# Weight tiles loaded one behind each half unit, and the recurrence's keys and values loaded from ScalarE

**Profiler page.** The page is one execution under the profiler, slowest core; times in us unless marked ns, Lnnn a source line. Parts: engine busy times, 40 slices in busy tenths (PEclk is TensorE's granted clock), DMA queues, the critical chain, the costliest instruction groups (busy, mean ns, idle before and its releaser), DMA issues. The chain is left out here.

```text
span 1175.2 us, 21086 instructions; the slowest of 8 cores (1152.2 to 1175.2 us)
## 1 busy us (share of the span) xinstructions
PE 1093.6 (93%) x7678; PEld 870.9 (74%) x7678; DVE 743.9 (63%) x2207; ACT 569.0 (48%) x1403; POOL 101.2 (9%) x105
## 2 busy tenths in 40 slices
PE   2899799799899999999999979989999989999997
PEld 1688677688777788777877858866588847888883
DVE  6887786587878777898678775474455335352221
ACT  4766744567563576575365645334432334454001
POOL 0111200001110001110010101000000021000000
PEclk9999899899999999999999989998999988999999
DMA  8886668745843754772653486474565244444810
GB/s 260 243 241 173 216 178 224 222 147 144 263 152 115 244 152 124 229 233 52 239 172 111 131 265 193 131 244 115 164 197 153 95 160 160 137 139 139 286 36 36
DMA packets 182262, 203.22 MB, mean 173 GB/s; under 512 B 57872, under 2 KB 140560, under 8 KB 182160
## 3 DMA queue, kind: packets, MB, share of 16 engines
q1 hardware_dynamic: 182160, 201.88, 56.2%
HBM read 155.45 MB, written 46.40 MB: 172 GB/s over the span
## 5 line engine op out<-in xcount | busy, mean ns | idle before, releaser
L826 PE MATMUL proj<-kept_h_high,kept_w_split 128*128 128x512 f32 x688 | 233.9, 405 | 0.1
L829 PE MATMUL proj<-kept_w_split,kept_h_high 128*128 128x512 f32 x512 | 180.2, 418 | 14.3 <-DVE kept_SH L1596 7.2
L787 PE MATMUL proj<-kept_xr,kept_w_whole 128*128 128x256 f32 (+1 forms) x768 | 181.2, 388 | 0.0
L787 PEld LDWEIGHTS proj<-kept_xr,kept_w_whole 128*128 128x128 f32 x768 | 144.3, 193 | 19.5
L826 PEld LDWEIGHTS proj<-kept_h_high,kept_w_split 128*128 128x128 f32 x688 | 131.2, 191 | 31.4 <-issue 3.4
L1487 DVE SCALAR_TENSOR_TENSOR states_cv<-states_craw,kept_cols,states_cv 128x256 f32<-128x256 f32 x288 | 122.1, 490 | 33.1 <-ACT states_cv L1175 33.1
L826 PE MATMUL proj<-kept_h_low,kept_w_split 128*128 128x512 f32 x344 | 136.0, 395 | 0.0
L829 PEld LDWEIGHTS proj<-kept_w_split,kept_h_high 128*128 128x128 f32 x512 | 101.4, 198 | 38.3 <-issue 8.6
L1825 POOL TENSOR_TENSOR states_cv<-states_cv,states_craw 128x512 f32<-128x512 f32 x48 | 65.7, 1369 | 644.6 <-ACT states_craw L1183 644.6
L829 PE MATMUL proj<-kept_w_split,kept_h_low 128*128 128x512 f32 x256 | 104.3, 407 | 0.0
L826 PEld LDWEIGHTS proj<-kept_h_low,kept_w_split 128*128 128x128 f32 x344 | 65.8, 191 | 11.7
(11 more groups left out here) (293 smaller groups left out, 1852.5 us busy)
## 6 DMA issues: line engine op xcount, KB each, us to landing
kept_w_split<-split_scratch SPq DMA_DIRECT2D x42, 1024.0 KB, 8.6
kept_w_whole<-w_tiles SPq DMA_DIRECT2D x84, 512.0 KB, 4.9
kept_w_exact<-w_tiles SPq DMA_DIRECT2D x38, 512.0 KB, 8.2
split_scratch<-kept_w_split SPq DMA_DIRECT2D x14, 1024.0 KB, 9.9
kv_scratch<-states_cv SPq DMA_DIRECT2D x48, 256.0 KB, 5.4
kept_xr<-x_turned SPq DMA_DIRECT2D x16, 512.0 KB, 7.2
blocks_scratch<-windows_ak SPq DMA_DIRECT2D x16, 512.0 KB, 4.7
windows_vin<-kv_scratch SPq DMA_DIRECT2D x16, 512.0 KB, 6.5
```

The costliest lines, as they stand in the source:

```text
L787: x = mm(p.result(u)[:, 0:cols.stop - cols.start], w[:, at, k, :], h[:, k, cols], start=(k == 0), stop=(k == KT - 1))
L826: x = mm(p.result(u)[:, 0:cols.stop - cols.start], w[:, s, k, :], h[:, k, cols], start=start, stop=stop)
L829: x = mm(p.result(u)[:], h[:, k, at:at + P], w[:, s:s + 4, k, :], start=start, stop=stop)
```

**Old kernel.**

| what | value |
|---|---|
| time, median of 3 runs | 1191.24 us (1189.24 to 1192.41) |
| span of the profiled execution | 1175.2 us on core 3, the slowest; 1152.2 us on core 6, the fastest |
| PE busy | 1093.6 us, 93% of the span |
| DVE, ACT, POOL busy | 63%, 48%, 9% |
| 1 MB split weight loads | 42, median 8.6 us from issue to landing |
| 512 KB whole weight loads | 84, median 4.9 us |
| key loads, 256 KB | 16, median 5.4 us (2.8 to 15.6) |
| value loads, 512 KB | 16, median 6.5 us |
| chain that ended last | PE 15%, DVE 2%, DMA 1% of the span; the rest is not attributed |

**Reference program.**

```python
h = rmsnorm(x, norm_w[l])
proj = einsum('bsd,dc->bsc', h, w_in[l])
y_a = a_b * causal_dwconv(a_c * a_x, conv_a[l]) * silu(a_z)          # then @ w_out_a
o_b = hgrn2_chunked(qb, kb, vb, log_f)                               # gated recurrence, 4 heads of 128; norm, silu(b_z), @ w_out_b
qkv = silu(causal_dwconv(concatenate([c_q, c_k, c_v], -1), conv_c[l]))
# gated delta rule, 8 value heads, per chunk: solve (I + m) [u, w] = [v, k exp(g)], then
e = u - w @ state
o = q_inter @ state + aqk @ e
state = exp(g_last) * state + k_state.T @ e                          # norm, silu(c_z), @ w_out_c
merged = gates[0] * y_a + gates[1] * y_b + gates[2] * y_c
out = rmsnorm(x + merged @ w_o, final_norm_w)
```

**Change tried.**

- Weight tiles: before, after every unit all tiles whose place in the ring was free were asked for, except that tiles with an entry in `held` waited for a given half unit of a block. Now at most one tile is asked for after each half of a large unit, and `held` is gone; the catch-up calls at the end of a block and at the start of the own stage are gone as well. The four tiles of "i" now come ahead of the last convolution tile in the order of loading, not behind it.
- `keys_in` and `values_in` are now in ScalarE's program, with the same waits, and go through ScalarE's queue. For the first window of a block `values_in` stands at step 8 of its window and not at step 6.

```diff
     def __init__(self, dm):
         self.dm = dm
         self.list, self.loads, self.last_use, self.no, self.slots = [], [], [], {}, []
-        self.phase_end, self.block_end, self.held = [], [], {}
+        self.phase_end, self.block_end = [], []
         for b in range(dm.blocks):
             if b == 0:
                 self.add("sum", (0,))
...
             f = i = None
             for t in range(dm.kv):
                 self.add("kv", (b, t), [dm.tile["c_k"] + t])
-                if t == dm.kv - 1:
+                if t == dm.kv - 2:
                     i = self.load([dm.tile["b_i"] + j for j in range(4)])
-                    self.held.update({n: (b, 24) for n in range(i, i + 4)})
                     if b == 0:
                         self.with_values = range(i, i + 4)
                 if t == AHEAD - 1:
                     f = self.load([dm.tile["b_f"] + j for j in range(4)])
-                    if b > 0:
-                        self.held.update({n: (b, 4) for n in range(f + 2, f + 4)})
                 if t == 1 and b > 0:
                     self.add("hs", (at - 1,))
                 if t in (2, 4, 6):
...
         self.units, self.loaded, self.split, self.lowered, self.stored = units, 0, 0, 0, 0
         self.gap, self.loaded_at = 0, []
 
-    def load_free(self, plan, done, now=(BLK, 0)):
-
-        us = self.units
-        while self.loaded < len(us.loads) and us.held.get(self.loaded, (0, 0)) <= now and (self.loaded < SLOTS or us.last_use[us.load_before(self.loaded)] < done):
+    def load_free(self, plan, done, most=None):
+
+        us, upto = self.units, len(self.units.loads) if most is None else self.loaded + most
+        while self.loaded < min(upto, len(us.loads)) and (self.loaded < SLOTS or us.last_use[us.load_before(self.loaded)] < done):
             if self.loaded >= SLOTS:
                 self.store_some(plan, us.load_before(self.loaded) + 1)
             plan.do("sp", "weights", self.loaded)
...
     if 0 <= v + 1 < dm.win:
         if (v + 1) % 4 == 0:
             put(3, "dve", "sums_spread", (v + 1) // 4)
-        put(5, "sp", "keys_in", v + 1)
+        put(5, "act", "keys_in", v + 1)
         put(7, "pe", "turn_k", v + 1)
         put(7, "act", "norms", v + 1)
         put(8, "dve", "scales", v + 1)
     if ahead:
         put(7, "act", "small_turn", v)
     if 0 <= w + 1 < dm.win:
-        put(6, "sp", "values_in", w + 1)
+        put(8 if (w + 1) % 4 == 0 else 6, "act", "values_in", w + 1)
     return at
 
 
...
         p.wait_taken(sp, U.no["i", w])
         sp.dma_start(D["own_h"][2, w - dm.first_own], B["vh"][:]).then_inc(S["v_out"], 16)
 
-    def wait_stored(w, tiles):
-
-        for i in range(CONVED):
-            sp.wait_ge(S["kv_out"][i], 16 * len(range(i, KV * (w // 4) + tiles, CONVED)))
-
-    def keys_in(w):
-        wait_stored(w, Q)
-        if w >= 2:
-            sp.wait_ge(S["kS"], 2 * (w - 1))
-        sp.dma_start(B["kin"][:, w % 2, :, :], D["kv"][0:Q, :, cut(w)].rearrange("t p n -> p t n")).then_inc(S["k_in"][w % 2], 16)
-
-    def values_in(w):
-        wait_stored(w, KV)
-        if w >= 1:
-            sp.wait_ge(S["tv"], 2 * w)
-        sp.dma_start(B["vin"][:], D["kv"][Q:KV, :, cut(w)].rearrange("t p n -> p t n")).then_inc(S["v_in"], 16)
-
     def blocks_out(v):
         sp.wait_ge(S["blocks"], v + 1)
         if v > 0:
...
             act.wait_ge(S["oW"], v - 1 - dm.first_own)
         fn(four(B["dec"], g), G[g][:], ACT.Exp).then_inc(S["dexp"], 1)
 
+    def wait_stored(w, tiles):
+
+        for i in range(CONVED):
+            act.wait_ge(S["kv_out"][i], 16 * len(range(i, KV * (w // 4) + tiles, CONVED)))
+
+    def keys_in(w):
+        wait_stored(w, Q)
+        if w >= 2:
+            act.wait_ge(S["kS"], 2 * (w - 1))
+        act.dma_start(B["kin"][:, w % 2, :, :], D["kv"][0:Q, :, cut(w)].rearrange("t p n -> p t n")).then_inc(S["k_in"][w % 2], 16)
+
+    def values_in(w):
+        wait_stored(w, KV)
+        if w >= 1:
+            act.wait_ge(S["tv"], 2 * w)
+        act.dma_start(B["vin"][:], D["kv"][Q:KV, :, cut(w)].rearrange("t p n -> p t n")).then_inc(S["v_in"], 16)
+
     def take_v(w):
         if w > 0:
             act.wait_ge(S["solved"], 2 * w)
...
                     plan.do(*step)
                 fall_due(gap)
                 gap += 1
+                ring.load_free(plan, u + part, 1)
         else:
             plan.do("pe", kind, u, *args)
             finish_unit(plan, due, units, u, gap - 1, dm)
-        if u + 1 < end:
-            ring.load_free(plan, u + 1, (block, gap))
     for g in sorted(due):
         fall_due(g)
     for g in sorted(windows):
...
         if k > 0:
             do("dve", "add_square", 0, k)
     do("dve", "bounds_begin")
-    ring.load_free(plan, 0, (0, 0))
+    ring.load_free(plan, 0)
     do("sp", "clear_inverses")
     gaps = 2 * (dm.kv + 8)
     windows, extra = place_windows(dm, gaps // 2, (-2, -1), gaps // 4), {}
...
                     do("dve", "split_h_low", 0, k - 1)
             do("dve", "split_h_low", 0, dm.kt - 1)
             do("act", "decay_rates")
-        run_units(plan, ring, units, dm, begin, units.block_end[b], of_block(windows), of_block(extra), b)
-        if b + 1 < dm.blocks:
-            ring.load_free(plan, units.block_end[b], (b + 1, 0))
+        run_units(plan, ring, units, dm, begin, units.block_end[b], of_block(windows), of_block(extra))
         begin = units.block_end[b]
     for engine in ("act", "dve", "pool"):
         do(engine, "states_over")
...
     first, end = units.phase_end[0], units.phase_end[1]
     big = sum(2 for u in range(first, end))
     windows = place_windows(dm, 0, range(dm.win - 4, dm.win + 1), big // 4)
-    ring.load_free(plan, first)
     run_units(plan, ring, units, dm, first, end, windows, {})
     plan.do("sp", "end_own")
     return plan
```

More of the change, by code:

```diff
@@ L753, in loads @@
     return dict(constants=constants, clear_inverses=clear_inverses, rows_in=rows_in, weights=weights, store_split=store_split,
-                store_forget=store_forget, store_key=store_key, store_value=store_value, keys_in=keys_in, values_in=values_in,
+                store_forget=store_forget, store_key=store_key, store_value=store_value,
                 store_kv=store_kv, blocks_out=blocks_out, small_in=small_in, small_out=small_out, turned_in=turned_in, inverse_in=inverse_in, store_z=store_z, store_ya=store_ya,
@@ L1090, in activations @@
 def activations(p, act):
-    nc, dm, B, S, U, K = p.nc, p.dm, p.buf, p.sem, p.units, p.bank
+    nc, dm, B, S, U, K, D = p.nc, p.dm, p.buf, p.sem, p.units, p.bank, p.dram
     V, Q, H, KT, KV = dm.vh, dm.qh, dm.hh, dm.kt, dm.kv
+    cut = lambda w: slice(w * P, (w + 1) * P)
     fn, eps = nc.scalar.activation, B["eps"][:, 0:1]
@@ L1376, in take_ac @@
         fn(B["ac"][:], p.result(u)[:, 0:HALO + dm.own], ACT.Copy).then_inc(free(u), 1)
-    return dict(w_high=w_high, take_ba=take_ba, softmax_exp=softmax_exp, softmax=softmax, decay_rates=decay_rates, square_h=square_h, rstd=rstd, split_h=split_h, take_kv=take_kv, first_tap=first_tap, sigmoid_kv=sigmoid_kv, sigmoid=sigmoid,
+    return dict(w_high=w_high, keys_in=keys_in, values_in=values_in, take_ba=take_ba, softmax_exp=softmax_exp, softmax=softmax, decay_rates=decay_rates, square_h=square_h, rstd=rstd, split_h=split_h, take_kv=take_kv, first_tap=first_tap, sigmoid_kv=sigmoid_kv, sigmoid=sigmoid,
                 decay_exp=decay_exp, decay_log=decay_log, decay_cols=decay_cols, sums_high=sums_high, take_forget=take_forget, forget_exp=forget_exp, forget_log=forget_log, forget_key=forget_key,
@@ L2461, in run_end, with run_units @@
         run_phase([(p, plan)], (end_loads, end_products, end_activations, end_vectors, end_pools))
-def run_units(plan, ring, units, dm, first, end, windows, extra, block=BLK):
+def run_units(plan, ring, units, dm, first, end, windows, extra):
     due, gap = {}, 0
```

**Forecast.** TensorE was taken to bound the kernel. Perhaps 17 us of core 3's key waits would go and about 2 us come back: 15 us off 1191 us, so 1176 us, with a range of 1164 to 1192 us.

**After the run.** New time over old: 1.0162, so slower.

The changed kernel is slower. Two executions took 1204.64 and 1213.88 us, against 1188.47 to 1192.41 us for four executions of the kernel before: a ratio of 1.0162, with a 95% interval of 1.012 to 1.0204. Two more executions took 1283 and 1287 us; in them the four cores of one die ran at a granted clock of 0.85 to 0.87, and they are left out of the ratio. Run once more on another chip, the same kernel stood at 1.0139 times the kernel before (1.0059 to 1.022). The forecast was 1176 us, with a range up to 1192 us: the time moved the other way.

The account below looks back on a forecast made before the run.

Parts of the forecast that it names:

- The bound: Where the change acts, TensorE bounds the kernel, busy 93% of the span; only what ends one of its waits pays.
- The step that failed: Key loads in ScalarE's queue have no weight tile ahead; of 23.0 us key waits on core 3, perhaps 17 us go.
- contention and later evictions: Cost of ScalarE issuing the key and value loads: about 2 us of the gain come back.
- ScalarE has time to spare: ScalarE, 48% busy, issues 32 transfers; its waits for stored keys and values should be short, as SyncE's 0.6 and 0.9 us.
- The spreading of the weights: Bursts of four 1 MB tiles spread over four half units; weights stay ahead, about five half units for the last convolution tile.
- the splitting changes nothing: In block 0 four value tiles are split one unit earlier; TensorE already waits 7.1 us for such tiles: no change.
- The way to slower: At each block's first values, late stores block ScalarE, delaying evictions: some 7 us per block, 1200 us; chance of slower 0.10.
- the gain of 15 us: Net gain forecast for the whole kernel of 1191 us: perhaps 17 us off core 3's key waits, about 2 us back.

**Why the prediction was wrong.**

**The bound was right.** TensorE bounds the kernel, and its longest wait, for the keys of the recurrence, was the place where this change could act. It did act there, in the other direction: the wait grew from 13.7 to 31.8 us in the mean of the cores, and all waits of TensorE from 69.8 to 84.5 us.

**The step that failed** was that a queue of their own takes the weight tiles out of the keys' way. The forecast was a fall of 17 us on the slowest core, with 2 us given back by contention and later evictions; the key waits there were 23.0 us before and 39.7 us after. The main cause of the slowdown is the move of the key loads to ScalarE. With the key loads alone put back with SyncE, the key waits fell from 31.8 to 3.5 us and all waits of TensorE from 84.5 to 71.2 us. Two things come together in that move, the shared transfer engines and a late issue, and neither makes the loss alone.

**The transfer engines are shared.** Weight tiles and keys go through the same 16 transfer engines whichever queue they are in. With the new weight loading, at most one tile asked for after each half unit, and the keys in SyncE's queue, 1.5 to 2 MB of weight tiles were asked for between the issue and the landing of such a key load, and it still landed 10.3 us after the release of the buffer, which is when TensorE's product has read the old keys. In ScalarE's queue, asked for as early and with 1.5 MB asked for behind it, it landed after 13.7 us, and TensorE's key waits were 15.3 us; with SyncE made to wait for the same release before it went on, as before the change, they were 14.7 us. With SyncE held back until the keys had landed, the landing came after 9.8 us and the key waits were 3.2 us. In the changed kernel, between issue and landing of one such load of 256 KB, SyncE's queue moved 2.98 MB, in 859 packets, mostly of 4 KB, while the keys and values moved 0.69 MB in packets of some 500 bytes. The Trainium skill, page "DMA: Bandwidth & Descriptors", section "Queues, rings and completion order", says that each transfer engine takes turns between the queues that have work, a packet at a time. The trace shows that both queues moved bytes in the same 10.5 us; in what turns was not read from it. The same page's "Rules for kernel authors" says that issuing from more engines does not help bandwidth. The traces agree in that there was no idle share to win: before the change SyncE's queue alone filled 99.8% of the engines' time between issue and landing of the same load on the same core, and after it the two queues filled 78.8% and 22.0% of it.

**The moment of issue was overlooked, and it carries the larger part.** The prediction counted that ScalarE has time to spare, not where in its program the load stands: behind the take of a unit's result. It asks 5.1 us after the buffer is free, where SyncE asked 0.1 us after it, and in these 5.1 us SyncE, no longer held there, asks for another 1 MB of weight tiles. Asked for at once, still in ScalarE's queue, the key waits were 15.3 us in place of 31.8 us, and all waits of TensorE 70.8 us in place of 84.5 us, which is what the kernel before has (69.8 us). Such a kernel, with SyncE held to the release as well, took 1.0037 times the time before (0.9913 to 1.0161), where the whole change on the same chip took 1.0139 times. So sharing alone lengthened the key waits but not, as far as these runs can tell, the kernel. Lateness alone did not do it either: with SyncE asking 3.8 us late the key waits stayed at 4.3 us, because the keys landed 10 us after the release either way, with no weight tile let ahead of them. How the loss would look with a late issue in ScalarE's queue and SyncE held back was not tried.

**The spreading of the weights was right for the keys, and gave nothing.** With the new weight loading alone, the waits for the keys fell from 13.7 to 5.4 us. A likely reason is that 2 MB in place of 4.5 MB had been asked for in the ten microseconds ahead of them. But the waits for split weight tiles rose from 8.0 to 19.3 us, and all waits of TensorE were 72.8 us against 69.8 us. The median spans of the two dies of four cores, 1159.9 and 1166.2 us against 1164.7 and 1162.5 us, show no gain, and the measured times, 1190.31 us (1171.10 to 1251.32) beside 1196.40 us (1187.35 to 1229.35), are too wide for one. The same held with SyncE kept back until the keys had landed: key waits 3.2 us, split-tile waits 19.7 us, all waits 72.1 us. Part of these waits, 6.2 us near the end of the states stage, stands in the changed kernel too and is told of below; why the rest came was not traced.

The keys alone moved to ScalarE, without the new weight loading, gave key waits of 24.0 us; the whole change has 31.8 us. The difference falls on three windows (the first, the second and the fifteenth: 7.6, 3.1 and 3.5 us in the mean of the cores, against 4.6, 0.9 and 0.9 us). The same three had 5.7, 0.6 and 2.0 us with the keys asked for at once and SyncE held to the release, and none with SyncE held to the landing. So what SyncE asks for beside the keys makes them wait there too.

**That the splitting changes nothing was a miss.** "No change" was forecast for having the value tiles split one unit earlier in the first block. There, some 140 us into the span, the wait for a split tile fell from 3.8 to 0.9 us in the mean of the cores. But near the end of the states stage a wait of 6.2 us for the split tile of one of the last convolution units is new, on every core. On the slowest core (VectorE makes the low part, L1512, which TensorE waits for):

```profile
724.33 1.45 DVE L1512 TENSOR_TENSOR kept_w_split<-kept_w_exact,kept_w_split 128x1024 fp32r<-128x1024 f32 x1 [1.98 <-ACT kept_w_split L1083]
```

```profile
725.93 0.76 PE L806 MATMUL proj<-kept_h_high,kept_w_split 128*128 128x512 f32 x1 [6.24 <-DVE kept_w_split L1512]
```

The load was in time, as the tile had landed at 704.9 us. ScalarE took its high part (L1083) only at 723.3 us, behind its steps for the unit before. So the prediction looked at when a tile is loaded and not at when it is split. All waits for split tiles grew from 8.0 to 11.9 us in the mean of the cores.

**The sum after the runs.** In the second run of the change the key waits are 30.8 us in the mean, 17.1 us more than before, and all waits of TensorE 85.6 us, 15.8 us more. The mean granted clock of the cores is 0.972 in place of 0.979, which over 1185 us is some 8 us by estimate: clock stretches at half rate, 1.2 GHz of 2.4, follow the waits. With all waits that makes 24 us; the median spans of the dies grew by 21.2 and 20.1 us. The 3 to 4 us by which the sum is too high were not traced.

**The way to slower was wrong too.** It was to be ScalarE held in its program by the stored values, with its evictions late, and a time of 1200 us. Its own terms, three blocks of 7 us each with the gain of 15 us halved, add up to 1204.5 us and not to 1200 us; that it lies near the measured time is luck, as the path was another. No wait of TensorE for an eviction of ScalarE is among the long ones; the values, asked for some 33 us ahead of use, cost nothing, as putting the keys alone back with SyncE left key waits of 3.5 us.

**What to carry to other kernels.**

A small load that is wanted soon is not made faster by a queue of its own while large transfers keep being asked for in another: it then shares with what comes behind it too. Put it in the same queue ahead of them, and look at how many bytes were asked for in the ten microseconds ahead of it. Before moving a load to another engine, read when that engine comes to the instruction, not how busy it is, and what the first engine will ask for in the time between. And count all waits of the engine that bounds the kernel, not only the one aimed at: here key waits of 3.2, 5.4 and 14.7 us went with the same 72 to 73 us in all.

**What the runs showed of the hardware.**

A transfer of 256 KB in packets of 512 bytes landed 10 us after the buffer's release in SyncE's queue, asked for at 0.1 or at 3.8 us, with the weight tiles spread and SyncE asking for none while it waited; in a second queue with the first one busy it landed 13.7 us after it when asked for at 0.1 us, and 15.6 us when asked for at 5.1 us.

In the first profile of the change the clock has a third level beside 1.00 and 0.50, 0.81, on all eight cores; most of it is in the last stage, whose code is unchanged. On core 2 (columns as above):

```profile
880.00:970.00 90.00, 85.09 (x684) 71.74 (x683) 42.83 (x146) 27.48 (x76) 2.20 (x10) 0.98 0.49 147
970.00:1060.00 90.00, 84.42 (x388) 66.97 (x387) 35.28 (x82) 34.35 (x93) 11.50 (x17) 0.90 0.47 148
1060.00:1140.00 80.00, 79.38 (x368) 68.78 (x367) 27.19 (x69) 23.96 (x75) 0.00 (x0) 0.89 0.57 177
```

It is absent from the profile of the kernel before and from the second one of the change. Where it comes from was not settled: it stood also in kernels with key waits of 4.3, 24.0 and 25.2 us (on two cores each) and 15.3 us (on all). The Trainium skill, page "TensorE: Matmul & The Clock Gate", section "Seeing it yourself", tells of a peak-current limit that takes a whole die to 13/16 of the clock. The value agrees; but in the kernel with late key loads by SyncE it was cores 2 and 3 alone (clock 0.956 and 0.959, the other six 0.976 to 0.984).
